# Block sums of the down projection's weights moved from VectorE to GpSimd, weight halves split in two blocks and started one panel later

## The chip, the core and the metric

The kernel runs on one core of a Trainium2 chip. A time is the device time of one execution in microseconds (us); the kernel before took 1661.82 us, the median of three runs (1661.21 to 1662.39). The engines are named as in the profile: PE is TensorE's matmul, PEld its weight load, DVE is VectorE, ACT is ScalarE, POOL is GpSimd and SP is the engine that issues the transfers. SBUF is the on-chip memory in which all operands lie, PSUM the banks into which PE writes.

## The reference

Two transformer layers run one after the other on x of 512 tokens by 1024 features, in float32: a gated linear attention layer and a hybrid layer (gated delta rule and sparse attention), each followed by an MLP. The change touches the two MLPs alone. Both compute

```
x = x + jnp.square(jax.nn.relu(h @ w1)) @ w2
```

with w1 of 1024 x 4096 (the up projection), w2 of 4096 x 1024 (the down projection) and h the normalised x.

## The kernel before, in words

Every float32 matmul is done as three: each operand is split into a high part that PE multiplies exactly (ACT's copy into a tile of type fp32r) and a low part, the rest (DVE's subtraction), and PE adds high x high, low x high and high x low in PSUM. So each weight block costs one ACT copy and one DVE subtraction before PE can use it.

An MLP is four groups (`GROUPS`) of 1024 hidden features. In a group PE first runs eight panels of the up projection (`pe_panel`, 24 matmuls each, lines 241 to 243, the weights in the tiles w_hi and w_lo). ACT takes each finished panel out of PSUM (line 1066), DVE squares it (line 1124) and forms sums and differences of hidden blocks (lines 1128 to 1134), and both split them (ACT lines 1074 to 1079, DVE line 1099). DVE also splits the weights of the panel after the next in each stage (`dve_split`, line 225).

Then comes the down projection of the group, done with seven block products in place of eight (`PRODUCTS`; a Strassen scheme on 2 x 2 blocks). Each product is cut in two halves along the hidden features, so there are 14 halves a group (`HALVES`). `pe_half` runs 12 matmuls a half, lines 997 to 999. Its weights are 128 x 1024 (two blocks `v` of 512): ACT copies them to d_hi (`act_w2_high`, line 1029), DVE subtracts to d_lo (`dve_w2_low`, line 1034). d_hi and d_lo have three buffers each. The weights of products 2, 3, 5 and 6 are not w2's own blocks but differences of them, which are formed in place in the tile `w2_raw` (it lies in the arena, and is named arena in the profile): `dve_w2_sum`, line 1052, eight instructions of 128 x 2 x 512 a group, two (one for each half `hf`) of each of four steps k:

- k = 0: b11 becomes b12 - b11, once the halves 0 and 1 are split; the halves 4 and 5 use it
- k = 1: b12 becomes b22 - b12; the halves 10 and 11 use it
- k = 2: b11 becomes b22 - b11, once the halves 4 and 5 are split; the halves 6 and 7 use it
- k = 3: b21 becomes b21 - b11; the halves 12 and 13 use it

Each engine's instructions run in the order in which its function writes them. Semaphores order the engines among one another: `w2_hi` counts ACT's copies, `w2_lo` DVE's low parts, `w2_t` the sums, `half_done` PE's halves. Before the change ACT and DVE treat half 0 in the stage of panel 4, half 1 in that of panel 5, half 2 in that of panel 6, and half 3 onward once the panels are over. DVE adds PE's results to the token rows (`add`, line 1113); this reads PSUM and SBUF.

POOL does nothing in either MLP. Elsewhere it does subtractions and products: line 231 in the sparse attention (a weight panel's low part, 128 x 1024), lines 813 to 834 in the first layer and lines 2507 to 2530 in the delta rule.

Of the kernel before, what the change touches and what calls it, by code (L numbers as in the profile page):

```python
# [16 lines left out]
F32 = mybir.dt.float32  # L17
F32R = mybir.dt.float32r
U32 = mybir.dt.uint32
ALU = mybir.AluOpType  # L20
# [4 lines left out]
SEQ, D, DFF = 512, 1024, 4096  # L25
# [74 lines left out]
def build(nc, t, out, const_square, const_wide, gb_rows):  # L100
    with ExitStack() as ctx:
# [843 lines left out]

        def w2_half(h):
            row, col = W2_AT[h // 2]
            return w2_raw[:, row + 2 * (h % 2):row + 2 * (h % 2) + 2, col * SEQ:(col + 1) * SEQ]

# [3 lines left out]
        def sp_mlp(sp, base, i, w1, w2):  # L953
# [5 lines left out]
            def down(g, hf, ks):  # L959
                n = GROUPS * i + g  # L960
                if g == 0:
                    sp.wait_ge(s["phase_done"], 8 * (i + 1))
                else:
                    sp.wait_ge(s["w2_lo"], HALVES * n - 1 + hf)
                for k in ks:
                    sp.dma_start(w2_raw[:, k, :], w2g[:, KT * g + k, :]).then_inc(w2_in[hf], 16)
# [15 lines left out]
        def pe_half(pe, i, n, h):  # L982
# [3 lines left out]
            pe.wait_ge(s["hid_lo"], 3 * (QT * n + 2 * hf + 1) + LO_AT[c])  # L986
            pe.wait_ge(s["w2_lo"], m + 1)
            for a in range(2):
                if hf == 0 and NS * n + BANK_READ[p][a] > 0:
                    pe.wait_ge(s["sum_r"], NS * n + BANK_READ[p][a])  # L990
                for v in range(2):
                    u = 2 * hf + v
                    first, end = hf == 0 and v == 0, hf == 1 and v == 1
                    tok = slice(a * P, (a + 1) * P)
                    left, left_lo = combos(i, 0, u, c, c + 1)[:, 0, tok], combos(i, 1, u, c, c + 1)[:, 0, tok]
                    o, right, right_lo = b[2 * pr + a][:], d_hi[m % 3][:, v], d_lo[m % 3][:, v]
                    pe.matmul(o, left, right, start=(new and first), stop=False, skip_group_check=True)  # L997
                    pe.matmul(o, left_lo, right, start=False, stop=False, skip_group_check=True)  # L998
                    last = pe.matmul(o, left, right_lo, start=False, stop=end, skip_group_check=True)  # L999
# [20 lines left out]
        def act_w2_high(act, n, h):  # L1020
# [6 lines left out]
            if m >= 3:  # L1027
                act.wait_ge(s["half_done"], m - 2)
            act.copy(d_hi[m % 3][:], w2_half(h)).then_inc(s["w2_hi"], 1)  # L1029

        def dve_w2_low(dve, n, h):
            m = HALVES * n + h
            dve.wait_ge(s["w2_hi"], m + 1)
            dve.tensor_tensor(d_lo[m % 3][:], w2_half(h), d_hi[m % 3][:].bitcast(F32), ALU.subtract).then_inc(s["w2_lo"], 1)  # L1034

        def dve_w2_sum(dve, n, k, hf):

            def block(row, col):
                return w2_raw[:, row + 2 * hf:row + 2 * hf + 2, col * SEQ:(col + 1) * SEQ]

            b11, b12, b21, b22 = block(0, 0), block(0, 1), block(QT, 0), block(QT, 1)
            if k == 0:
                dve.wait_ge(w2_in[hf], 16 * 4 * (n + 1))
                dve.wait_ge(s["w2_lo"], HALVES * n + hf + 1)
            elif k == 1:
                dve.wait_ge(s["w2_t"], 8 * n + hf + 1)
            elif k == 2:
                dve.wait_ge(s["w2_lo"], HALVES * n + 4 + hf + 1)
            else:
                dve.wait_ge(s["w2_t"], 8 * n + 4 + hf + 1)  # L1050
            o, left, right = ((b11, b12, b11), (b12, b22, b12), (b11, b22, b11), (b21, b21, b11))[k]
            dve.tensor_tensor(o, left, right, ALU.subtract).then_inc(s["w2_t"], 1)  # L1052

        def act_mlp(act, base, i):
            for g in range(GROUPS):
                n = GROUPS * i + g
                for j in range(KT):
# [22 lines left out]
                    if g == 0 and j in (2, 3):  # L1080
                        act_token_squares(act, i, j - 2)
                    if 4 <= j < 7:
                        act_w2_high(act, n, j - 4)
                for h in range(3, HALVES):
# [4 lines left out]
        def dve_mlp(dve, base, i):  # L1089
# [26 lines left out]
            for g in range(GROUPS):  # L1116
                n = GROUPS * i + g
                for j in range(KT):
# [23 lines left out]
                    if g == 0 and j == 4:  # L1142
                        dve_token_root(dve, i)
                    if 4 <= j < 7:
                        dve_w2_low(dve, n, j - 4)
                    if 5 <= j < 7:
                        dve_w2_sum(dve, n, 0, j - 5)
                if g == 0:
                    dve.wait_ge(s["tok_r"], 3 * (i + 1))
                    dve.wait_ge(s["xt_sb"], KT * (i + 1))  # L1150
                for hf in range(2):
                    dve_w2_sum(dve, n, 1, hf)
                for h in range(1, HALVES):
                    if h % 2 == 0:
                        add(n, h // 2 - 1, 1)
                    if 3 <= h + 2 < HALVES:
                        dve_w2_low(dve, n, h + 2)
                    if h in (2, 3):
                        dve_w2_sum(dve, n, 2, h - 2)
                    if h in (5, 6):  # L1160
                        dve_w2_sum(dve, n, 3, h - 5)
                    if h % 2 == 1 and h < HALVES - 1:
# [6 lines left out]
            if i == 0:  # L1169
                dve_back(dve, lambda a: add(GROUPS - 1, NP - 1, a))  # L1170


# [25 lines left out]
        def dve_gained(dve, k):  # L1198
# [6 lines left out]
            if k == 6:  # L1205
                dve.wait_ge(s["w2_lo"], HALVES * GROUPS)
            dve.tensor_tensor(quad_room(k, 1), xt[:, tt, j * SEQ:(j + 1) * SEQ], g_rep[:, j * SEQ:(j + 1) * SEQ],
# [1403 lines left out]
        def _(pool):  # L2611
            fence(pool, 1)
            pool_gla(pool)
            fence(pool, 2)
            pool_in1(pool)
            pool_att(pool)
            fence(pool, 3)
            pool_gdn(pool)
            fence(pool, 4)


# [20 lines left out]
```

## Time and profile before

| | us |
|---|---|
| median of three runs | 1661.82 |
| the profiled execution, its own time | 1662.39 |
| its span in the trace, first to last instruction | 1660.4 |
| PE busy | 1592.1 (96%) |
| DVE busy | 1168.2 (70%) |
| ACT busy | 762.6 (46%) |
| POOL busy | 221.5 (13%) |
| mean granted clock of TensorE | 0.987 of full speed |

The first MLP runs from about 290 to 640 us of the span, the second from about 1320 to its end. A row of the timeline gives start, duration, engine, line, operation, output and inputs, a count, and in brackets how long the engine had been idle and what ended that. Instructions of DVE, ACT and POOL overlap their successor by about 0.1 us, so a start-to-start distance is a little shorter than a duration. A busy share of PE near 100% says that nothing but a wait of PE's own can be won back, and that every wait that is added ahead of PE adds to the time.

### The profile page before, as it was taken

What the parts mean: (1) busy time and instruction counts of PE and PEld (TensorE: products, weight loads), DVE (VectorE), ACT (ScalarE), POOL (GpSimd) and SP (SyncE); (2) the same over time, 40 slices, a digit from 0 to 9 for tenths busy, and PEclk for the clock granted to TensorE, in tenths of its full rate; (3) what the DMA queues carried; (4) which work ended last, traced back from release to release, by engine and by line L of the source; (5) the groups of instructions that cost most, each with busy time, mean ns of one, the idle gap of its engine ahead of it and who ended that gap; (6) DMA issues with size and microseconds to landing.
All of it is one profiled execution on the core that took longest, in us unless ns stands there. A gap on an engine that the chain in (4) does not pass through costs nothing.

```text
span 1660.4 us, 24024 instructions
## 1 busy us (share of the span) xinstructions
PE 1592.1 (96%) x9298; PEld 1270.9 (77%) x9298; DVE 1168.2 (70%) x1773; ACT 762.6 (46%) x1166; POOL 221.5 (13%) x206
## 2 busy tenths in 40 slices
PE   6999989999999999999999999999999999999999
PEld 3777767878787877667667887878888887878787
DVE  5555544696969696788586758576685487777878
ACT  5455543644434346424554545363453362525243
POOL 0233340000000000133410501305031000000000
PEclk8999999999999999999999999999999999999999
DMA  4222212524141412223203123121320351414131
GB/s 146 77 64 65 77 39 78 194 64 133 57 147 42 155 32 70 64 72 81 66 1 101 53 64 85 44 77 40 89 64 24 108 175 64 139 64 140 64 102 51
DMA packets 197856, 135.85 MB, mean 82 GB/s; under 512 B 10667, under 2 KB 185276, under 8 KB 197748
## 3 DMA queue, kind: packets, MB, share of 16 engines
q1 hardware_dynamic: 197748, 134.36, 26.9%
q8 instruction: 74, 1.21, 0.3%
q14 instruction: 34, 0.28, 0.1%
HBM read 132.16 MB, written 2.18 MB: 81 GB/s over the span
## 4 chain that ended last, share of the span: by engine, by line
PE 69%; DVE 17%; issue 7%; ACT 4%; POOL 1%; DMA 1%; SPq 0%; ACTq 0%; DVEq 0%; POOLq 0%; PEldq 0%
PE bank L241 9%; PE bank L243 9%; PE bank L242 9%; PE bank L997 5%; PE bank L998 5%; PE bank L999 5%; PE bank L505 4%; PE bank L2007 4%; PE bank L507 3%; PE bank L506 3%; DVE w_lo L225 3%; DVE arena L1052 2%; DVE arena L2311 2%; DVE d_lo L1034 2%; ACT w_hi L221 1%
## 5 line engine op out<-in xcount | busy, mean ns | idle before, releaser
L225 DVE TENSOR_TENSOR w_lo<-raw,w_hi 128x1024 fp32r<-128x1024 f32 x154 | 192.6, 1251 | 86.1 <-ACT w_hi L221 85.5
L241 PE MATMUL bank<-m_hi,w_hi 128*128 128x512 f32 x592 | 235.1, 397 | 4.3 <-POOL w_lo L231 2.8
L242 PE MATMUL bank<-m_lo,w_hi 128*128 128x512 f32 x592 | 231.6, 391 | 0.0
L243 PE MATMUL bank<-m_hi,w_lo 128*128 128x512 f32 x592 | 231.6, 391 | 0.0
L221 ACT CAST w_hi<-raw 128x1024 fp32r<-128x1024 f32 x170 | 177.7, 1045 | 89.9 <-PE bank L243 55.9
L1029 ACT CAST d_hi<-arena 128x1024 fp32r<-128x1024 f32 x112 | 117.3, 1049 | 135.4 <-PE bank L999 89.2
L241 PE MATMUL bank<-h_hi,w_hi 128*128 128x512 f32 x368 | 147.4, 401 | 10.9 <-DVE h_lo L376 6.6
L1034 DVE TENSOR_TENSOR d_lo<-arena,d_hi 128x1024 fp32r<-128x1024 f32 x112 | 135.5, 1217 | 18.5 <-ACT d_hi L1029 18.5
L243 PE MATMUL bank<-h_hi,w_lo 128*128 128x512 f32 x368 | 145.5, 395 | 0.0
L242 PE MATMUL bank<-h_lo,w_hi 128*128 128x512 f32 x368 | 145.5, 395 | 0.0
L241 PEld LDWEIGHTS bank<-m_hi,w_hi 128*128 128x128 f32 x592 | 111.8, 189 | 30.6 <-POOL w_lo L231 3.2
L242 PEld LDWEIGHTS bank<-m_lo,w_hi 128*128 128x128 f32 x592 | 111.9, 189 | 23.7 <-issue 1.0
L243 PEld LDWEIGHTS bank<-m_hi,w_lo 128*128 128x128 f32 x592 | 111.8, 189 | 23.7
L1066 ACT ACTIVATE x<-bank 128x512 f32<-128x512 f32 x64 | 38.2, 597 | 180.2 <-PE bank L243 177.1
L1124 DVE TENSOR_TENSOR x<-x 128x512 f32<-128x512 f32 x64 | 44.1, 689 | 100.5 <-ACT x L1066 100.5
L1113 DVE SCALAR_TENSOR_TENSOR arena<-bank,cols,arena 128x512 f32<-128x512 f32 x128 | 90.0, 743 | 18.2 <-PE bank L999 18.2
L505 PE MATMUL bank<-m_hi,w_hi 128*128 128x512 f32 x208 | 93.2, 448 | 4.7 <-DVEq L275 4.2
L241 PEld LDWEIGHTS bank<-h_hi,w_hi 128*128 128x128 f32 x368 | 70.4, 191 | 31.2 <-issue 8.2
L2507 POOL TENSOR_TENSOR arena<-arena,half_masks 128x256 f32<-128x256 f32 x48 | 43.7, 931 | 310.9 <-DVE arena L2375 310.9
L507 PE MATMUL bank<-m_hi,w_lo 128*128 128x512 f32 x208 | 83.0, 399 | 0.0
L506 PE MATMUL bank<-m_lo,w_hi 128*128 128x512 f32 x208 | 82.7, 398 | 0.0
L243 PEld LDWEIGHTS bank<-h_hi,w_lo 128*128 128x128 f32 x368 | 70.3, 191 | 15.0
(327 smaller groups left out, 3363.1 us busy)
## 6 DMA issues: line engine op xcount, KB each, us to landing
raw<-in_w_in SPq DMA_DIRECT2D x64, 512.0 KB, 3.8
raw<-in_l_w_ff SPq DMA_DIRECT2D x32, 512.0 KB, 4.1
arena<-in_l_w_ff SPq DMA_DIRECT2D x32, 512.0 KB, 5.6
raw<-in_w_mlp_up SPq DMA_DIRECT2D x32, 512.0 KB, 4.1
arena<-in_w_mlp_down SPq DMA_DIRECT2D x32, 512.0 KB, 5.6
raw<-in_l_w_in SPq DMA_DIRECT2D x24, 512.0 KB, 3.8
raw<-in_l_w_out SPq DMA_DIRECT2D x8, 512.0 KB, 4.2
arena<-gb_rows SPq DMA_DIRECT2D x16, 256.0 KB, 4.8
```

The source lines that it names most:

```text
L221: act.copy(w_hi[q.par][:], raw[q.par][:]).then_inc(s["w_hi_ready"], 1)
L225: dve.tensor_tensor(w_lo[q.par][:], raw[q.par][:], w_hi[q.par][:].bitcast(F32), ALU.subtract).then_inc(s["w_ready"], 1)
L241: pe.matmul(g_bank[q.par][:], w_hi[q.par][:, k], hi[:, k], start=(k == 0), stop=False)
L242: pe.matmul(g_bank[q.par][:], w_hi[q.par][:, k], lo[:, k], start=False, stop=False)
L243: last = pe.matmul(g_bank[q.par][:], w_lo[q.par][:, k], hi[:, k], start=False, stop=(k == KT - 1))
L505: pe.matmul(g_bank[q.par][:], w_hi[q.par][:, k], hi[:, k], start=(k == 0), stop=False)
L506: pe.matmul(g_bank[q.par][:], w_hi[q.par][:, k], lo[:, k], start=False, stop=False)
L507: last = pe.matmul(g_bank[q.par][:], w_lo[q.par][:, k], hi[:, k], start=False, stop=(k == KT - 1))
L997: pe.matmul(o, left, right, start=(new and first), stop=False, skip_group_check=True)
L1029: act.copy(d_hi[m % 3][:], w2_half(h)).then_inc(s["w2_hi"], 1)
L1034: dve.tensor_tensor(d_lo[m % 3][:], w2_half(h), d_hi[m % 3][:].bitcast(F32), ALU.subtract).then_inc(s["w2_lo"], 1)
L1113: dve.scalar_tensor_tensor(y, b[2 * PRODUCTS[p][1] + a][:], r_tok[:, tt:tt + 1], y, ALU.mult, ALU.add).then_inc(s["sum_r"], 1)
```

## The change

It does four things. The four steps of block sums are written for POOL instead of DVE, in a new function `pool_mlp`, which waits for the same events. A half's weights are copied and subtracted in two instructions of 128 x 512 in place of one of 128 x 1024, on ACT and on DVE, and PE waits for each block by itself. The halves 0, 1 and 2 are treated in the stages of panels 5, 6 and 7 in place of 4, 5 and 6. The counts of `w2_lo` and `w2_hi` are doubled to match.

```diff
-        def w2_half(h):
+        def w2_block(h, u):
             row, col = W2_AT[h // 2]
-            return w2_raw[:, row + 2 * (h % 2):row + 2 * (h % 2) + 2, col * SEQ:(col + 1) * SEQ]
+            return w2_raw[:, row + u, col * SEQ:(col + 1) * SEQ]
...
-                    sp.wait_ge(s["w2_lo"], HALVES * n - 1 + hf)
+                    sp.wait_ge(s["w2_lo"], 2 * HALVES * n - 2 + 2 * hf)
...
-            pe.wait_ge(s["w2_lo"], m + 1)
             for a in range(2):
...
                 for v in range(2):
                     u = 2 * hf + v
+                    if a == 0:
+                        pe.wait_ge(s["w2_lo"], 2 * m + v + 1)
...
-            act.copy(d_hi[m % 3][:], w2_half(h)).then_inc(s["w2_hi"], 1)
+            for v in range(2):
+                act.copy(d_hi[m % 3][:, v], w2_block(h, 2 * hf + v)).then_inc(s["w2_hi"], 1)
...
-            dve.wait_ge(s["w2_hi"], m + 1)
-            dve.tensor_tensor(d_lo[m % 3][:], w2_half(h), d_hi[m % 3][:].bitcast(F32), ALU.subtract).then_inc(s["w2_lo"], 1)
+            for v in range(2):
+                dve.wait_ge(s["w2_hi"], 2 * m + v + 1)
+                dve.tensor_tensor(d_lo[m % 3][:, v], w2_block(h, 2 * (h % 2) + v), d_hi[m % 3][:, v].bitcast(F32),
+                                  ALU.subtract).then_inc(s["w2_lo"], 1)
...
-                    if 4 <= j < 7:
-                        act_w2_high(act, n, j - 4)
+                    if j >= 5:
+                        act_w2_high(act, n, j - 5)
...
-                    if 4 <= j < 7:
-                        dve_w2_low(dve, n, j - 4)
-                    if 5 <= j < 7:
-                        dve_w2_sum(dve, n, 0, j - 5)
+                    if j >= 5:
+                        dve_w2_low(dve, n, j - 5)
...
-                for hf in range(2):
-                    dve_w2_sum(dve, n, 1, hf)
...
-                    if h in (2, 3):
-                        dve_w2_sum(dve, n, 2, h - 2)
-                    if h in (5, 6):
-                        dve_w2_sum(dve, n, 3, h - 5)
...
+        def pool_mlp(pool, i):
+            for g in range(GROUPS):
+                n = GROUPS * i + g
+
+                def block(row, col, hf):
+                    return w2_raw[:, row + 2 * hf:row + 2 * hf + 2, col * SEQ:(col + 1) * SEQ]
+
+                for hf in range(2):
+                    pool.wait_ge(w2_in[hf], 16 * 4 * (n + 1))
+                    pool.wait_ge(s["w2_lo"], 2 * (HALVES * n + hf) + 2)
+                    pool.tensor_tensor(block(0, 0, hf), block(0, 1, hf), block(0, 0, hf), ALU.subtract).then_inc(s["w2_t"], 1)
+                for hf in range(2):
+                    pool.wait_ge(s["w2_t"], 8 * n + hf + 1)
+                    pool.tensor_tensor(block(0, 1, hf), block(QT, 1, hf), block(0, 1, hf), ALU.subtract).then_inc(s["w2_t"], 1)
+                for hf in range(2):
+                    pool.wait_ge(s["w2_lo"], 2 * (HALVES * n + 4 + hf) + 2)
+                    pool.tensor_tensor(block(0, 0, hf), block(QT, 1, hf), block(0, 0, hf), ALU.subtract).then_inc(s["w2_t"], 1)
+                for hf in range(2):
+                    pool.wait_ge(s["w2_t"], 8 * n + 4 + hf + 1)
+                    pool.tensor_tensor(block(QT, 0, hf), block(QT, 0, hf), block(0, 0, hf), ALU.subtract).then_inc(s["w2_t"], 1)
...
+            pool_mlp(pool, 0)
             pool_in1(pool)
...
             fence(pool, 4)
+            pool_mlp(pool, 1)
```

DVE's queue before, from the low part of half 2 (treated in the stage of panel 6) through the stage of panel 7 to the low part of half 3 and the first two additions of results. L1052 are the block sums, L1034 the low parts of w2, L225 that of the next panel's weights.

```order
L1034 TENSOR_TENSOR d_lo<-arena,d_hi 128x1024
L1052 TENSOR_TENSOR arena<-arena 128x2x512
L1124 TENSOR_TENSOR x<-x 128x512
L1130 TENSOR_TENSOR x<-x 128x256
L1132 TENSOR_TENSOR x<-x 128x256
L1134 TENSOR_TENSOR x<-x 128x256
L225 TENSOR_TENSOR w_lo<-raw,w_hi 128x1024
L1099 TENSOR_TENSOR m_lo<-x,m_hi 128x512
L1099 TENSOR_TENSOR e_lo<-x,e_hi 128x768
L1052 TENSOR_TENSOR arena<-arena 128x2x512 x2
L1034 TENSOR_TENSOR d_lo<-arena,d_hi 128x1024
L1113 SCALAR_TENSOR_TENSOR arena<-bank,cols,arena 128x512 x2
```

The same stretch of DVE's queue in the changed kernel. There L1037 is the low part of w2 by blocks, L1110 and L1116 to L1120 are the old L1124 and L1130 to L1134, L1085 the old L1099, and L1099 the old L1113.

```order
L1037 TENSOR_TENSOR d_lo<-arena,d_hi 128x512 x2
L1110 TENSOR_TENSOR x<-x 128x512
L1116 TENSOR_TENSOR x<-x 128x256
L1118 TENSOR_TENSOR x<-x 128x256
L1120 TENSOR_TENSOR x<-x 128x256
L225 TENSOR_TENSOR w_lo<-raw,w_hi 128x1024
L1085 TENSOR_TENSOR m_lo<-x,m_hi 128x512
L1085 TENSOR_TENSOR e_lo<-x,e_hi 128x768
L1037 TENSOR_TENSOR d_lo<-arena,d_hi 128x512 x4
L1099 SCALAR_TENSOR_TENSOR arena<-bank,cols,arena 128x512 x2
```

The first row is now half 1, and the four blocks at the end are the halves 2 and 3: half 2 has moved behind the whole stage of panel 7, and the sums are gone.

POOL's queue, at the point between the first layer's loop and the later phases: the first group of the first MLP in the changed kernel.

```order
 L804 REGISTER_ALU
 L804 COMPARE_AND_BRANCH
+L1160 TENSOR_TENSOR arena<-arena 128x2x512 x2
+L1163 TENSOR_TENSOR arena<-arena 128x2x512 x2
+L1166 TENSOR_TENSOR arena<-arena 128x2x512 x2
+L1169 TENSOR_TENSOR arena<-arena 128x2x512 x2
```

The eight sums stand behind one another on POOL, and nothing else stands between the groups; the queue was empty there before.

## Rows read from the trace of the kernel before

**Rows 1.** The page: busy time of each engine, its share of the span, instructions.

```profile
PE 1592.1 (96%) x9298; PEld 1270.9 (77%) x9298; DVE 1168.2 (70%) x1773; ACT 762.6 (46%) x1166; POOL 221.5 (13%) x206
```

**Rows 2.** Waits of PE over the span: in total us, times, longest us.

```profile
PE bank L997 <- DVE d_lo L1034: 12.0, 8, 1.6
PE bank L997 <- issue: 2.0, 1, 2.0
```

**Rows 3.** Timeline, PE, first group of the first MLP: start, duration, [idle before].

```profile
336.51 0.40 PE L997 MATMUL bank<-d_hi,m_hi 128*128 128x512 f32 x1
...
342.13 0.40 PE L997 MATMUL bank<-d_hi,m_hi 128*128 128x512 f32 x1
...
346.62 0.47 PE L997 MATMUL bank<-d_hi,m_hi 128*128 128x512 f32 x1 [1.59 <-DVE d_lo L1034]
```

**Rows 4.** Timeline, DVE, the same group.

```profile
326.46 0.69 DVE L1124 TENSOR_TENSOR x<-x 128x512 f32<-128x512 f32 x1 [0.47 <-ACT x L1066]
...
331.06 1.22 DVE L1034 TENSOR_TENSOR d_lo<-arena,d_hi 128x1024 fp32r<-128x1024 f32 x1
...
334.05 0.43 DVE L1128 TENSOR_TENSOR x<-x 128x256 f32<-128x256 f32 x1
...
335.52 0.68 DVE L1099 TENSOR_TENSOR m_lo<-x,m_hi 128x512 fp32r<-128x512 f32 x1
...
342.98 2.35 DVE L1052 TENSOR_TENSOR arena<-arena 128x1024 f32<-128x1024 f32 x2
345.25 1.22 DVE L1034 TENSOR_TENSOR d_lo<-arena,d_hi 128x1024 fp32r<-128x1024 f32 x1
```

**Rows 5.** Timeline, ACT, the same group.

```profile
336.71 0.60 ACT L1066 ACTIVATE x<-bank 128x512 f32<-128x512 f32 x1 [0.64 <-PE bank L243]
```

**Rows 6.** Timeline, POOL, in the first layer and in the sparse attention.

```profile
131.11 0.73 POOL L830 TENSOR_TENSOR arena<-arena 128x256 f32<-128x256 f32 x1
131.80 1.71 POOL L813 TENSOR_TENSOR arena<-arena 128x256 f32<-128x256 f32 x1
718.25 2.42 POOL L231 TENSOR_TENSOR w_lo<-raw,w_hi 128x1024 fp32r<-128x1024 f32 x1 [8.61 <-ACT w_hi L221]
724.25 2.35 POOL L231 TENSOR_TENSOR w_lo<-raw,w_hi 128x1024 fp32r<-128x1024 f32 x1
946.80 2.50 POOL L2525 TENSOR_TENSOR arena<-arena,masks 128x512 f32<-128x512 f32 x2
```

**Rows 7.** Timeline, DVE, at the same times.

```profile
131.25 1.67 DVE L225 TENSOR_TENSOR w_lo<-raw,w_hi 128x1024 fp32r<-128x1024 f32 x1 [2.44 <-ACT w_hi L221]
132.85 1.22 DVE L715 TENSOR_TENSOR arena<-arena 128x512 f32<-128x512 f32 x1
718.98 2.11 DVE L1734 TENSOR_TENSOR arena<-arena 128x384 f32<-128x384 f32 x1
724.50 2.65 DVE L1734 TENSOR_TENSOR arena<-arena 128x512 f32<-128x512 f32 x1
727.84 0.69 DVE L1734 TENSOR_TENSOR arena<-arena 128x512 f32<-128x512 f32 x1
948.20 0.69 DVE L2451 TENSOR_TENSOR arena<-arena,bank 128x512 f32<-128x512 f32 x1 [0.24 <-PE bank L2007]
```

**Rows 8.** Windows after a wait of PE: length, busy (count) by engine, granted clock, DMA.

```profile
744.00:746.00 2.00, 2.00 (x6) 1.52 (x5) 1.92 (x6) 0.00 (x0) 0.61 (x1) 0.50 0.87 228
748.00:750.00 2.00, 2.00 (x10) 1.61 (x9) 1.93 (x8) 0.00 (x0) 0.00 (x0) 0.92 0.00 0
```

**Rows 9.** Timeline, PE, the matmuls after that wait.

```profile
742.22 0.79 PE L241 MATMUL bank<-m_hi,w_hi 128*128 128x512 f32 x1 [2.77 <-POOL w_lo L231]
742.81 0.63 PE L242 MATMUL bank<-m_lo,w_hi 128*128 128x512 f32 x1
...
748.34 0.39 PE L243 MATMUL bank<-m_hi,w_lo 128*128 128x512 f32 x1
748.57 0.40 PE L241 MATMUL bank<-m_hi,w_hi 128*128 128x512 f32 x1
```

More of the change, by code:

```diff
@@ L1028, in act_w2_high @@
                 act.wait_ge(s["half_done"], m - 2)
-            act.copy(d_hi[m % 3][:], w2_half(h)).then_inc(s["w2_hi"], 1)
+            for v in range(2):
+                act.copy(d_hi[m % 3][:, v], w2_block(h, 2 * hf + v)).then_inc(s["w2_hi"], 1)
         def dve_w2_low(dve, n, h):
             m = HALVES * n + h
-            dve.wait_ge(s["w2_hi"], m + 1)
-            dve.tensor_tensor(d_lo[m % 3][:], w2_half(h), d_hi[m % 3][:].bitcast(F32), ALU.subtract).then_inc(s["w2_lo"], 1)
[L1036 to L1052, printed above, removed]
+            for v in range(2):
+                dve.wait_ge(s["w2_hi"], 2 * m + v + 1)
+                dve.tensor_tensor(d_lo[m % 3][:, v], w2_block(h, 2 * (h % 2) + v), d_hi[m % 3][:, v].bitcast(F32),
+                                  ALU.subtract).then_inc(s["w2_lo"], 1)
         def act_mlp(act, base, i):
@@ L1205, in dve_gained @@
             if k == 6:
-                dve.wait_ge(s["w2_lo"], HALVES * GROUPS)
+                dve.wait_ge(s["w2_lo"], 2 * HALVES * GROUPS)
             dve.tensor_tensor(quad_room(k, 1), xt[:, tt, j * SEQ:(j + 1) * SEQ], g_rep[:, j * SEQ:(j + 1) * SEQ],
```

## The prediction, made before the changed kernel was run

> **What bounds the kernel now.** Read the page's first part first: PE is busy for 1592.1 of 1660.4 us, 96% [rows 1], so the time is PE's work plus its waits, and an edit elsewhere matters only through a wait of PE. The waits of PE come second. In the two MLPs they are short: PE waits for DVE's low part of w2 (line 1034) eight times, 12.0 us in total, once in each of the 4 + 4 groups, and once 2.0 us at the end of the first MLP [rows 2]. All that the change can win is there: 14 us.
>
> The timeline of one group shows the cause. PE starts half 0 of the down projection at 336.51 and half 2 at 342.13, 2.81 us a half (12 matmuls, 0.234 us apart), and then sits idle for 1.59 us ahead of half 3, until 346.62 [rows 3]. DVE's low part of half 3 stands in its queue behind two block sums that begin at 342.98 and take 2.35 us together; it starts at 345.25, takes 1.22, and PE goes on 0.15 us after its end [rows 4]. DVE is late, and the sums are part of its work. That speaks for the change. But DVE's next pieces of work, the squares, differences and low parts, all read two operands in SBUF, and the question is what they do beside a POOL that does the same.
>
> **What POOL costs DVE.** In the MLPs POOL is idle, so the answer lies in other stages. A 128x1024 subtraction takes POOL 2.35 to 2.42 us [rows 6], DVE 1.22 [rows 4]. POOL's instruction at 724.25 ends at 726.60. DVE's 128x512 product is dispatched inside it, at 724.50, and takes 2.65 us where the same instruction takes 0.69 at 727.84: it did its work when POOL was done (726.60 - 0.14 + 0.69 = 727.15, its recorded end). The same at 718.98, inside POOL's instruction at 718.25: 2.11 us for an even shorter one of 128x384, which ends 0.42 past POOL [rows 6, 7]. It goes the other way too: POOL's 128x256 at 131.80 takes 1.71 where its neighbour takes 0.73, and ends 0.59 after DVE's L225; that L225 itself was held to 1.67 by POOL's instruction before, and DVE's next, at 132.85, waits for POOL again (1.22 for a 0.69 instruction). So the two take turns, one whole instruction each, even where both have the next one ready. A DVE instruction with one input in PSUM is not held: L2451 at 948.20 keeps its 0.69 beside a POOL pair that runs from 946.80 to 949.30 [rows 6, 7].
>
> The Trainium skill has this as a rule (SBUF — State Buffer, section "Who interferes with whom"): a DVE instruction with two SBUF inputs and a GpSimd instruction that reads SBUF exclude one another for the whole instruction, and the second to issue fully blocks. By that rule the sum below stands; by a view in which POOL's time is free it would be the 1652 us of the first rival. The trace agrees with the rule.
>
> One POOL sum therefore costs a waiting DVE 2.39 of POOL's own, less 0.14 at its end (as in the two sums above) and about as much at its start, where POOL gets the port ahead of the recorded end of DVE's instruction (132.92 - 0.14 + 0.73 = 133.51, the end of POOL's 1.71): 2.1 us. The sum that it replaces cost DVE 1.13 (start to start). The edit takes eight sums of 1.13 (9.0 us a group) off DVE and puts up to eight holds of 2.1 (17 us) on it, in the stretch where DVE is what PE waits for.
>
> **The walk through one group**, on the clock of [rows 3 to 5]. Steps from start to start are durations less 0.09 where nothing is waited for: 0.60 for 128x512 (0.68), 1.13 for 128x1024.
> - Stage of panel 5: the low part of half 0 starts at 331.06, now as two blocks of 0.60 (1.20 in place of 1.13: splitting costs 0.07 a half on DVE, about 0.1 on ACT, which has room). DVE dispatches the square of panel 6 at 332.26. The first POOL sum asks just after it and has the port from 332.8 to 335.1. DVE's next (0.43 long) waits: 2.1 us late.
> - Stage of panel 6: 335.1 + 0.34 + 1.13 + 0.60 + 1.20 (difference, w_lo, m_lo, two blocks of half 1) = 338.4 for the square of panel 7. ACT has had that panel ready since 336.71 + 0.60 = 337.3 [rows 5], so 1.0 of the 2.1 is left.
> - Stage of panel 7: from the square to the low part of w2 DVE needs 4.60 (326.46 to 331.06, the same seven instructions [rows 4]). Three POOL sums are ready behind half 1: the second of k = 0 and both of k = 1. They take three turns: 6.3. So the first block of half 2 starts at 338.4 + 4.6 + 6.3 = 349.3, ends at 350.0, and PE starts half 2 at 350.1. It was due at 342.13: 8.0 us of wait in place of 1.6.
> - Here the later start of the halves counts. Half 2's low part was done in stage 6 and now lies behind stage 7. Without POOL it would end at 337.34 + 4.60 + 0.69 = 342.6: a wait of 0.65.
> - Halves 4 to 7: low part of half 4 done at 354.3. Then the sums of k = 2 and k = 3, four in a row, take turns with the blocks of halves 5, 6 and 7. ACT's copy for half 6 follows the first of them (357.2); DVE's first block of half 6 waits for the second sum until 360.0, its second block for the third until 362.8, and is done at 363.5. PE starts half 6 on time at 361.3, but wants the second block at 362.0: 1.6 us. Half 7's first block waits for the fourth sum, and costs 0.7. DVE's additions are not held, since they read PSUM.
> - Later halves need sums that are long done, and SP's loads of the next w2 wait for the low parts of halves 12 and 13, which stay in time.
>
> A group waits 8.0 + 2.3 = 10.3 us. Eight are 82.4. The last group has no w_lo in its stages 6 and 7: less 1.1. The 12.0 of [rows 2] go; the 2.0 at the end of the first MLP I leave, as DVE is not ahead there. Sum: 82.4 - 1.1 - 12.0 = +69.3.
>
> **The clock.** After a wait of 2.77 us PE's granted clock was 0.50 (the 1.2 GHz level) from its restart until about 748: matmuls 0.63 long and 0.43 apart in place of 0.23 [rows 8, 9]. That is some 14 matmuls at 0.20 more, 2.7 us. A wait of 8 us should bring it on each time. About 2.3 of it falls ahead of the halves 6 and 7, where PE would wait anyway; 0.4 x 8 = 3 us remain. Bounds: 0, and the whole 8 x 2.7 = 22.
>
> Against its own profiled time of 1662.4 the sum is 1662.4 + 72 = 1734.7; against the median of 1661.8 it is 1734.
>
> **Bounds of the unknown.** No row shows POOL on a 128x2x512 view, nor DVE's 128x256 beside a 2.4 us hold. The nearest durations, 2.35 and 2.42, move a group's six effective holds by 0.3 at most: 2 us in all. If one of the three holds of stage 7 falls into a gap of DVE, a group costs 2.1 less, 17 in all. From below, with no hold at all, it is the first rival.
>
> **Rivals.**
> - No conflict (the other side: faster). POOL's sums run beside DVE. Then half 2 waits 0.65 in seven groups, 4.6 in total, and 14.0 us of waits go: -9.4, 1652. It decides if a 128x256 DVE instruction keeps its 0.43 while a POOL sum runs. For it: POOL has 2.4 us of room for each sum and PE needs none before half 4. Against it: every DVE row with two SBUF inputs in [rows 7]. 7%.
> - DVE keeps the port while it has instructions queued, and POOL gets only gaps. For it: POOL's 1.71 shows that it can be held. Against it: DVE's 1.22 just after. One hold less ahead of half 2: 72 - 17, 1717. 10%.
> - The clock falls and its loss isn't covered, because slow halves free ACT's and DVE's buffers late: +19 on the forecast, 1753. 9%.
> - The waits added and removed cancel, within 0.2% (3.3 us, about what this kernel's measurement can tell from no change): it would need holds of 1.1, not 2.1. 2%.
>
> **How the numbers follow.** Forecast 1734, chance 72%, with 1722 to 1745 as its own spread. The range 1708 to 1752 takes in the second rival and most of the clock's bound, and leaves out the first. Faster by over 0.2%: 7%. Within: 2%. Slower: 91%.
>
> **What would show it.** PE's waits for the low part of w2: about 8 us once a group, and 1 to 2 us at the second block of half 6. DVE: the 128x256 differences of the last panel's stage at 2.5 us in place of 0.43, three in a row. POOL: sums of 2.4 to 2.8 us. A mean granted clock near 0.97 in place of 0.987. Wrong would be: differences at 0.43 beside POOL's sums, or waits of PE at half 3 or 4, which would mean that the sums themselves come late.

## The result

The changed kernel takes 1727.87 us (median of four runs, 1726.03 to 1728.57) against 1661.51 for the kernel before in the same session. The ratio is 1.0399, with a 95% interval of 1.0381 to 1.0417: 66 us slower. The forecast was 1734, the range 1708 to 1752.

The first part of the page, to be held against [rows 1]:

```profile
PE 1609.2 (93%) x9298; PEld 1281.7 (74%) x9298; DVE 1217.7 (70%) x1821; ACT 771.1 (45%) x1278; POOL 388.1 (22%) x270
```

POOL has 167 us more, as the 64 sums would make at 2.6 us each. DVE should have become lighter by 64 sums of 1.2, 78 us, and is 50 us heavier: an instruction that is held counts as busy. PE has 17 us more for the same 9298 matmuls, which goes with the clock (mean granted clock 0.968 against 0.987). PE's waits, against [rows 2]:

```profile
PE bank L998 <- DVE d_lo L1037: 64.4, 13, 7.7
```

The 14 us of waits, 12.0 of them for DVE's low part of w2 and 2.0 listed under issue, have become 64, all for that low part. Where it comes from is read in one group. These are the timelines of DVE, POOL and PE in the first group of the first MLP, as in [rows 3, 4]; this execution reaches the group 1.8 us earlier on its own clock (PE starts half 0 at 334.7, not 336.5). First DVE:

```profile
330.42 0.68 DVE L1110 TENSOR_TENSOR x<-x 128x512 f32<-128x512 f32 x1
331.13 2.50 DVE L1114 TENSOR_TENSOR x<-x 128x256 f32<-128x256 f32 x1
...
336.50 0.68 DVE L1110 TENSOR_TENSOR x<-x 128x512 f32<-128x512 f32 x1
337.21 2.52 DVE L1116 TENSOR_TENSOR x<-x 128x256 f32<-128x256 f32 x1
339.76 2.47 DVE L1118 TENSOR_TENSOR x<-x 128x256 f32<-128x256 f32 x1
342.26 2.45 DVE L1120 TENSOR_TENSOR x<-x 128x256 f32<-128x256 f32 x1
...
347.24 2.48 DVE L1037 TENSOR_TENSOR d_lo<-arena,d_hi 128x512 fp32r<-128x512 f32 x4
349.65 1.40 DVE L1099 SCALAR_TENSOR_TENSOR arena<-bank,cols,arena 128x512 f32<-128x512 f32 x2
...
355.81 1.40 DVE L1099 SCALAR_TENSOR_TENSOR arena<-bank,cols,arena 128x512 f32<-128x512 f32 x2
357.12 8.02 DVE L1037 TENSOR_TENSOR d_lo<-arena,d_hi 128x512 fp32r<-128x512 f32 x4
```

POOL:

```profile
330.67 2.68 POOL L1160 TENSOR_TENSOR arena<-arena 128x1024 f32<-128x1024 f32 x1 [96.11 <-DVE d_lo L1037]
336.72 2.73 POOL L1160 TENSOR_TENSOR arena<-arena 128x1024 f32<-128x1024 f32 x1 [3.37 <-DVE d_lo L1037]
339.40 5.03 POOL L1163 TENSOR_TENSOR arena<-arena 128x1024 f32<-128x1024 f32 x2
...
355.96 2.40 POOL L1166 TENSOR_TENSOR arena<-arena 128x1024 f32<-128x1024 f32 x1 [1.23 <-DVE d_lo L1037]
358.33 5.67 POOL L1169 TENSOR_TENSOR arena<-arena 128x1024 f32<-128x1024 f32 x2
```

PE:

```profile
348.07 0.76 PE L998 MATMUL bank<-d_hi,m_hi 128*128 128x512 f32 x1 [7.63 <-DVE d_lo L1037]
...
364.69 0.47 PE L998 MATMUL bank<-d_hi,e_hi 128*128 128x512 f32 x1 [0.43 <-DVE d_lo L1037]
```

The reader should look at DVE's three differences from 337.21 on. Before, they took 0.43 us each; now 2.45 to 2.52, and each begins as a POOL sum is running and ends as it gives way. Between 337.2 and 344.7 DVE does 1.3 us of work. The additions (L1099), one of whose operands is in PSUM, are not held: two take 1.40 at 349.65, where POOL is idle, and 1.40 at 355.81, beside POOL's sum of 355.96. The four blocks of 128x512 at 357.12 take 8.02 us, where four such blocks take 2.48 at 347.24, beside an idle POOL.

The clock, in windows as in [rows 8] (the granted clock is the third number from the end):

```profile
342.00:346.00 4.00, 0.00 (x0) 0.00 (x0) 3.97 (x4) 1.25 (x2) 2.43 (x1) 0.96 0.00 0
346.00:350.00 4.00, 1.93 (x5) 1.58 (x6) 4.00 (x7) 2.69 (x6) 0.00 (x0) 0.50 0.45 131
350.00:352.00 2.00, 2.00 (x6) 1.56 (x5) 2.00 (x4) 0.00 (x0) 0.00 (x0) 0.50 0.00 0
354.00:356.00 2.00, 2.00 (x11) 1.59 (x9) 2.00 (x3) 0.35 (x1) 0.77 (x2) 1.00 0.00 0
```

PE restarts at 348.07 at half its clock, after 7.63 us of idling, and has it back by about 353.

### The profile page after: what moved, and what is told of

Read it like the earlier page. It is cut to its first block, busy times and chain, and to the rows that moved or that the text cites. A ratio compares the mean times of both kernels' runs of the same rounds, so it can differ in the third digit from the quotient of the medians.

```text
span 1727.3 us, 24247 instructions
## 1 busy us (share of the span) xinstructions
PE 1609.2 (93%) x9298; PEld 1281.7 (74%) x9298; DVE 1217.7 (70%) x1821; ACT 771.1 (45%) x1278; POOL 388.1 (22%) x270
## 3 DMA queue, kind: packets, MB, share of 16 engines
q8 instruction: 74, 1.21, 0.3%
## 4 chain that ended last, share of the span: by engine, by line
PE 65%; DVE 21%; issue 7%; ACT 4%; POOL 1%; DMA 1%; SPq 0%; PEldq 0%; POOLq 0%; ACTq 0%; DVEq 0%; PEld 0%
PE bank L241 9%; PE bank L243 9%; PE bank L242 9%; PE bank L998 5%; PE bank L999 4%; PE bank L1000 4%; PE bank L2007 4%; PE bank L505 3%; DVE d_lo L1037 3%; PE bank L507 3%; PE bank L506 3%; DVE w_lo L225 3%; DVE arena L2311 2%; DVE x L1116 1%; DVE x L1118 1%
## 5 line engine op out<-in xcount | busy, mean ns | idle before, releaser
L225 DVE TENSOR_TENSOR w_lo<-raw,w_hi 128x1024 fp32r<-128x1024 f32 x154 | 192.8, 1253 | 84.8 <-ACT w_hi L221 84.2
L243 PE MATMUL bank<-m_hi,w_lo 128*128 128x512 f32 x592 | 231.1, 390 | 0.0
L242 PE MATMUL bank<-m_lo,w_hi 128*128 128x512 f32 x592 | 230.9, 390 | 0.0
L1037 DVE TENSOR_TENSOR d_lo<-arena,d_hi 128x512 fp32r<-128x512 f32 x224 | 189.8, 897 | 27.9 <-ACT d_hi L1031 27.9
L1031 ACT CAST d_hi<-arena 128x512 fp32r<-128x512 f32 x224 | 125.9, 617 | 141.4 <-PE bank L1000 138.0
L1160 POOL TENSOR_TENSOR arena<-arena 128x1024 f32<-128x1024 f32 x16 | 43.4, 2710 | 590.0 <-DVE d_lo L1037 590.0
L1110 DVE TENSOR_TENSOR x<-x 128x512 f32<-128x512 f32 x64 | 44.1, 690 | 109.5 <-ACT x L1052 109.5
L1052 ACT ACTIVATE x<-bank 128x512 f32<-128x512 f32 x64 | 38.2, 596 | 181.3 <-PE bank L243 178.2
L1099 DVE SCALAR_TENSOR_TENSOR arena<-bank,cols,arena 128x512 f32<-128x512 f32 x128 | 90.7, 741 | 21.5 <-PE bank L1000 21.1
L998 PE MATMUL bank<-d_hi,m_hi 128*128 128x512 f32 x128 | 54.8, 428 | 30.6 <-DVE d_lo L1037 30.6
L998 PE MATMUL bank<-d_hi,h_hi 128*128 128x512 f32 x128 | 54.8, 428 | 29.6 <-DVE d_lo L1037 29.6
```

Source lines behind the costliest of these rows:

```text
L225: dve.tensor_tensor(w_lo[q.par][:], raw[q.par][:], w_hi[q.par][:].bitcast(F32), ALU.subtract).then_inc(s["w_ready"], 1)
L242: pe.matmul(g_bank[q.par][:], w_hi[q.par][:, k], lo[:, k], start=False, stop=False)
L243: last = pe.matmul(g_bank[q.par][:], w_lo[q.par][:, k], hi[:, k], start=False, stop=(k == KT - 1))
L1031: act.copy(d_hi[m % 3][:, v], w2_block(h, 2 * hf + v)).then_inc(s["w2_hi"], 1)
L1037: dve.tensor_tensor(d_lo[m % 3][:, v], w2_block(h, 2 * (h % 2) + v), d_hi[m % 3][:, v].bitcast(F32), ALU.subtract).then_inc(s["w2_lo"], 1)
L1099: dve.scalar_tensor_tensor(y, b[2 * PRODUCTS[p][1] + a][:], r_tok[:, tt:tt + 1], y, ALU.mult, ALU.add).then_inc(s["sum_r"], 1)
```

## The experiments

Eleven runs, in three sessions of four, four and three; the ratio of each is to the kernel before in its own session.

| kernel | sums | blocks | one panel later | us | ratio (95%) |
|---|---|---|---|---|---|
| the change | POOL | yes | yes | 1727.87 | 1.0399 (1.0381 to 1.0417) |
| sums_on_dve | DVE | yes | yes | 1671.67 | 1.0061 (1.0045 to 1.0078) |
| pool_only | POOL | no | no | 1699.89 | 1.0233 (1.0216 to 1.0251) |
| blocks_only | DVE | yes | no | 1656.43 | 0.9978 (0.9969 to 0.9987) |
| shift_only | DVE | no | yes | 1673.19 | 1.0087 (1.0069 to 1.0105) |
| pool_k1_late | POOL, other order | yes | yes | 1722.27 | 1.0383 (1.0365 to 1.0400) |
| filler | POOL | yes | yes | 1725.11 | 1.0403 (1.0386 to 1.0421) |
| writes_only | POOL, memsets | yes | yes | 1646.68 | 0.9914 (0.9897 to 0.9930) |
| pool_copy | POOL, copies | yes | yes | 1669.50 | 1.0057 (1.0037 to 1.0077) |
| late_k1 | DVE, k = 1 late | no | no | 1645.67 | 0.9901 (0.9884 to 0.9917) |
| late_k1_blocks | DVE, k = 1 late | yes | no | 1643.85 | 0.9906 (0.9891 to 0.9921) |

### Is it the port, or the schedule?

The theory, called the port theory in what was expected, is that POOL's sums and DVE's instructions with two inputs in SBUF exclude one another. The rival is that the schedule costs the time: later starts, split instructions, sums that come late. The sharpest test leaves the schedule as it is and takes only POOL's reading away.

**writes_only**

```diff
-                    pool.tensor_tensor(block(0, 0, hf), block(0, 1, hf), block(0, 0, hf), ALU.subtract).then_inc(s["w2_t"], 1)
+                    pool.memset(block(0, 0, hf), 0.0).then_inc(s["w2_t"], 1)
```

and so for the other three sums. The kernel leaves the sums out, so its result is not the reference's; PE, ACT and DVE run the same instructions.

> The changed kernel with POOL's eight block sums a group replaced by eight memsets of the same 128x2x512 blocks: same place, same waits, same semaphores, but POOL reads nothing (so products 2, 3, 5 and 6 use wrong weights; PE, ACT and DVE do the same instructions). Port theory (POOL and DVE's two-input instructions take turns): without POOL reads nothing is held, DVE's 128x256 differences are back at 0.43 us, PE's wait ahead of half 2 falls from 7.6 to about 0.65 us, and the time is that of the first rival, 1650 to 1656 us. Schedule theory (the later start of the halves, the splitting and sums that come late cost the time): the waits stay at 6 us or more and the time stays above 1710. Between them, if a writing POOL instruction also holds DVE: a memset is shorter than a sum, so 1665 to 1700.

Measured: 1646.68 us, 0.9914. DVE's stage of panel 7, from the timeline of this run:

```profile
336.28 0.42 DVE L1116 TENSOR_TENSOR x<-x 128x256 f32<-128x256 f32 x1
336.74 0.42 DVE L1118 TENSOR_TENSOR x<-x 128x256 f32<-128x256 f32 x1
337.20 0.42 DVE L1120 TENSOR_TENSOR x<-x 128x256 f32<-128x256 f32 x1
...
340.15 2.49 DVE L1037 TENSOR_TENSOR d_lo<-arena,d_hi 128x512 fp32r<-128x512 f32 x4
```

POOL in the same stretch:

```profile
334.68 0.95 POOL L1160 MEMSET arena<- 128x1024 f32 x1 [3.02 <-DVE d_lo L1037]
335.58 1.85 POOL L1163 MEMSET arena<- 128x1024 f32 x2
```

POOL works beside all three differences (beside the start of the last), and they take 0.42. PE's waits for DVE's low part are 3.7 us in seven pieces of at most 0.6, and half 2 starts 0.63 late: the 0.65 of the walk without POOL. So the waits, the places and the lateness of the halves are not the cause. A memset is shorter than a sum, 0.96 against 2.4, so this run alone doesn't exclude that sums come late; the changed kernel's trace does: the sums for the halves 4 and 5 are done at 339.45, and ACT copies half 4 at 347.56. Only in two of the eight groups does ACT wait for a sum at all, 1.7 us ahead of its copy for half 7, and PE waits 0.53 and 0.56 ahead of half 7 there, against 0.43 and 0.54 in two groups without that. Nor does it show what a long write would do; but an instruction held for 0.96 would show at 336.28, and none is. The time came out 3.3 us under the range that was given. Part of this is that a wait that goes is worth more than its length, as told under late_k1; another part is that the 2.0 us at the end of the first MLP went too.

**pool_copy**

```diff
-                    pool.tensor_tensor(block(0, 0, hf), block(0, 1, hf), block(0, 0, hf), ALU.subtract).then_inc(s["w2_t"], 1)
+                    pool.tensor_copy(block(0, 0, hf), block(0, 1, hf)).then_inc(s["w2_t"], 1)
```

and the other three in the same way, each from another block than it writes. This kernel too leaves the sums out.

> The changed kernel with POOL's eight subtractions a group replaced by copies of one SBUF block (same places, waits and semaphores; products 2, 3, 5 and 6 use other weights). It tells whether it is POOL's reading that holds DVE: writing alone did not. If reading does, DVE's 128x256 differences are held for the length of the copy: with a copy of about 1 to 1.3 us (a memset took 0.96) three holds of 0.8 to 1.1 ahead of half 2, so a wait of 3.5 to 4.5 us a group: 1670 to 1695. If only two inputs on both sides collide: no hold, 1645 to 1652.

Measured: 1669.50 us, 1.0057. The same stretch of DVE:

```profile
334.80 1.43 DVE L1110 TENSOR_TENSOR x<-x 128x512 f32<-128x512 f32 x1 [0.28 <-ACT x L1052]
336.27 1.15 DVE L1116 TENSOR_TENSOR x<-x 128x256 f32<-128x256 f32 x1
337.45 1.14 DVE L1118 TENSOR_TENSOR x<-x 128x256 f32<-128x256 f32 x1
338.63 0.43 DVE L1120 TENSOR_TENSOR x<-x 128x256 f32<-128x256 f32 x1
```

And of POOL:

```profile
334.65 1.05 POOL L1160 COPY arena<-arena 128x1024 f32<-128x1024 f32 x1 [3.35 <-DVE d_lo L1037]
335.63 2.69 POOL L1163 COPY arena<-arena 128x1024 f32<-128x1024 f32 x2
```

A copy of 1.05 us, hardly longer than the memset, holds DVE: 1.15 in place of 0.43 and 1.43 in place of 0.69, 0.7 us for each of three. PE's waits are 20.6 us in eight, 2.6 a group. The sum of the walk with a hold of 0.72: 0.65 + 3 x 0.72 = 2.8. The expected wait was 3.5 to 4.5 us, from holds of 0.8 to 1.1, and the time is just under its range for it. In four of the eight groups the wait is followed by six to eight matmuls at the lower clock, and a group takes 86.7 to 86.9 us there, 85.3 otherwise. The price follows the length of the POOL instruction, and it is its reading that collides; one input is enough. The Trainium skill states just this split (SBUF — State Buffer, section "Who interferes with whom"): a DVE instruction with two SBUF inputs contends with a GpSimd instruction that reads SBUF, not with one that only writes. The trace agrees, with 0.42, 1.15 and 2.5 us for the same difference beside a memset, a copy and a sum.

### One part at a time

**sums_on_dve**

```diff
+                    if 5 <= j < 7:
+                        dve_w2_sum(dve, n, 0, j - 5)
...
-            pool_mlp(pool, 0)
...
-            pool_mlp(pool, 1)
```

with the steps k = 1 to 3 also back at their places in DVE's queue.

> The changed kernel with the eight block sums back on DVE, at their old places in its queue; blocks and the later start stay. Port theory: the 66 us are gone except for what the later start costs: half 2 waits about 0.65, half 3 about 1.8 as its low part stands behind the sums of k = 1, a wait of some 0.3 ahead of half 6: 2.8 a group against 1.6 before, so 1667 to 1671 us. Schedule theory: at least half of the loss stays, above 1695.

Measured: 1671.67 us, 1.0061, 0.7 us above the range that was given. PE waits 20.1 us in 17 for DVE's low part. So 56 of the 66 us are the sums' place on POOL.

**pool_only**

```diff
-                        dve_w2_sum(dve, n, 0, j - 5)
...
+            pool_mlp(pool, 0)
...
+            pool_mlp(pool, 1)
```

on the kernel before, the other steps removed from DVE likewise.

> The kernel before with the sums on POOL and nothing else (whole halves of 128x1024, started in the stages of panels 4, 5 and 6). Port theory: POOL's holds now fall into the stages of panels 5, 6 and 7 too, but the low part of half 2 lies ahead of stage 7, so PE waits at half 1 (for the hidden values' low part) and at halves 3, 6, 7, 8: some 6 to 7 us a group in place of 1.6: 1695 to 1710 us, better than the whole change. Schedule theory: without the later start and the splitting the sums on POOL are free: 1650 to 1665.

Measured: 1699.89 us, 1.0233. PE's waits for DVE in the down projection, by line:

```profile
PE bank L997 <- DVE m_lo L1099: 12.6, 4, 3.3
PE bank L997 <- DVE h_lo L1099: 9.5, 3, 3.4
PE bank L997 <- DVE d_lo L1034: 5.9, 10, 2.1
```

DVE's stage of panel 6 in the first group:

```profile
331.23 2.50 DVE L1128 TENSOR_TENSOR x<-x 128x256 f32<-128x256 f32 x1
333.65 3.43 DVE L225 TENSOR_TENSOR w_lo<-raw,w_hi 128x1024 fp32r<-128x1024 f32 x1
337.00 2.82 DVE L1099 TENSOR_TENSOR m_lo<-x,m_hi 128x512 fp32r<-128x512 f32 x1
```

Three holds fall here as well, one stage earlier, and PE now waits for another thing, the low part of the hidden values: at half 1, about 3 us in seven of the eight groups. In the kernel before, m_lo was done at 336.20 (335.52 + 0.68) and half 1 starts at 339.32 (half 0's 336.51 + 2.81): 3.1 us of room, which swallow half of three holds of 2.1. The sums on POOL cost 39 us on the old schedule and 56 on the new one. With the later start three holds stand ahead of half 2's low part, which has no such room.

**blocks_only**

```diff
-                    if j >= 5:
-                        act_w2_high(act, n, j - 5)
+                    if 4 <= j < 7:
+                        act_w2_high(act, n, j - 4)
```

(this against the changed kernel; DVE's calls likewise, and the sums back on DVE)

> The kernel before with one part of the change: each half's weights split in two instructions of 128x512 on ACT and DVE, and PE waits by block. Sums on DVE, halves 0 to 2 in the stages of panels 4 to 6. DVE pays 0.07 us more a half, but PE can start half 3 when its first block is done, 0.6 us earlier: the wait of 1.6 ahead of half 3 falls to about 1.2, that ahead of half 6 grows to 0.3. -1 to -4 against before: 1657 to 1660 us. If splitting were what costs in the change, above 1664.

Measured: 1656.43 us, 0.9978 (0.9969 to 0.9987). Splitting alone is a gain of 4 us: PE's waits for DVE's low part are 11.9 us in 16, that ahead of half 3 is 1.21 in place of 1.59, and PE's start on a first block is worth more than the 0.07 us a half that DVE pays. In the traces the MLPs are only 2.0 us shorter; where the other 2 us come from stays open.

**shift_only**

```diff
-                    if 4 <= j < 7:
-                        act_w2_high(act, n, j - 4)
+                    if j >= 5:
+                        act_w2_high(act, n, j - 5)
```

on the kernel before, DVE's calls likewise.

> The kernel before with one part of the change: halves 0, 1 and 2 treated in the stages of panels 5, 6 and 7 in place of 4, 5 and 6; sums on DVE, whole halves. Half 2's low part then ends after stage 7, at 337.3 + 4.6 + 1.22 in the group of rows 3 and 4, and needs two stages' sums ahead of it: waits of about 1.2 ahead of half 2 and 1.7 ahead of half 3 in place of 1.6: +10, 1669 to 1674 us. If the later start costs nothing, 1661.

Measured: 1673.19 us, 1.0087. The later start is a loss of 14 us, more than the 10 that were given, though within the range in us, as the kernel before took 2 us less on the chip of this run (1659.07). Half 2's low part stands behind stage 7 now. PE waits 2.4 to 2.5 us ahead of half 2 and up to 0.4 ahead of half 3 (1.8 and 0.4 in the last group), where 1.2 and 1.7 were expected: the same sum, but in four of the eight groups the one longer wait is followed by seven or eight matmuls at the lower clock, and these groups are 0.7 us longer. That is about 3 of the 4 us.

### How many holds, and where

**pool_k1_late**

```diff
-        W2_T = {2: 0, 5: 2, 3: 4, 6: 6}
+        W2_T = {2: 0, 3: 2, 5: 4, 6: 6}
```

with `pool_mlp`'s loops in the order k = 0, 2, 1, 3.

> The changed kernel with POOL's order of sums k = 0, 2, 1, 3 in place of 0, 1, 2, 3 (W2_T renumbered): the two sums of k = 1 no longer run in the stage of panel 7 but after those of k = 2. A dose test of the hold. Port theory at 2.1 us a hold: two holds fewer ahead of half 2, so PE's wait there falls from 7.6 to about 3.5 us; the two sums then hold DVE around halves 6 to 9, which gives back up to 2.8 us a group. Sum: 1715 to 1723 us against 1727.9. If only the existence of POOL's work mattered and not where it falls, the time stays at 1728; if the sums of k = 1 cost nothing later on, 1694.

Measured: 1722.27 us, 1.0383; its median lies in the expected range, but the interval of its ratio overlaps the change's (1.0365 to 1.0400 against 1.0381 to 1.0417), so no more than a small gain can be claimed. The timelines say where it went. DVE:

```profile
336.67 2.50 DVE L1116 TENSOR_TENSOR x<-x 128x256 f32<-128x256 f32 x1
339.20 0.42 DVE L1118 TENSOR_TENSOR x<-x 128x256 f32<-128x256 f32 x1
...
352.49 10.21 DVE L1037 TENSOR_TENSOR d_lo<-arena,d_hi 128x512 fp32r<-128x512 f32 x4
```

POOL:

```profile
353.69 5.68 POOL L1166 TENSOR_TENSOR arena<-arena 128x1024 f32<-128x1024 f32 x2
359.33 5.63 POOL L1169 TENSOR_TENSOR arena<-arena 128x1024 f32<-128x1024 f32 x2
```

One hold is left in stage 7, and PE's wait ahead of half 2 is 3.6 in place of 7.7 us, as two holds fewer should give. But the two sums now stand in the next stretch, where four blocks take 10.21 us: all four are held (1.79, 2.90, 2.89 and 2.86 us). PE now waits 1.75 us at the second block of half 7 and 0.6 ahead of half 8. A group takes 91.8 us where the change's takes 93.1, so moving the holds pays little.

**filler**

```diff
+                    if h == 2:
+                        q = up_panel(base, g, 6)
+                        pe.wait_ge(bank_free[q.par], q.k + 2)
+                        for f in range(28):
+                            pe.matmul(g_bank[q.par][:], lay_in[i][0][:, f % KT, 0:P], lay_in[i][0][:, f % KT],
+                                      start=True, stop=True)
```

> The changed kernel with 28 matmuls of PE (6.4 us) into a free bank ahead of half 2, whose result nobody reads: they lie inside the 7.6 us wait, so that PE isn't idle and its clock doesn't fall. It measures what the lower clock costs. My account: the clock loses 2.6 us a group, of which 1.9 would otherwise be waits ahead of the halves 6 and 7 (the wait ahead of half 6 grows from 0.4 to 1.6 us or so): 8 x 0.7, so 1719 to 1725 us. If the whole loss is on the path: 8 x 2.6, 1707. If the clock falls all the same, no gain: 1728 or more.

Measured: 1725.11 us, 1.0403 (1.0386 to 1.0421), with a mean granted clock of 0.991 in the profiled execution: the clock did not fall. PE's restart ahead of half 2, and its wait inside half 6, from the timeline:

```profile
348.55 0.47 PE L998 MATMUL bank<-d_hi,m_hi 128*128 128x512 f32 x1 [1.35 <-DVE d_lo L1043]
...
361.96 0.50 PE L998 MATMUL bank<-d_hi,e_hi 128*128 128x512 f32 x1 [1.35 <-DVE d_lo L1043]
```

The ratio is that of the change: they differ by 0.0004, and each is known to within 0.0018, so the lower clock costs at most some 0.2% here, though it slows 9 to 14 matmuls in a group of the change (21 in one). The gain of 3 to 9 us that was expected does not show in the timed runs, though their median lies at the edge of its range in us. In the one profiled execution of each, from half 0 of the first group to the last matmul of the second MLP, it is 1382.8 against 1389.0 us, and 3.3 of these 6 us lie in the MLPs. What is excluded is that the whole loss is on the path (1707).

Where the loss is covered can be read too. When PE is fast it waits three times, 3.2 us together in the first group: 1.35 is what the fillers leave of the wait ahead of half 2, 1.35 stands at the second block of half 6, and 0.55 ahead of half 7. From half 2 to half 7 PE loses 2.3 us to these waits; in the change it loses 2.6 on the same way, most of it to the clock.

### A version that beats both

**late_k1**

```diff
-        W2_T = {2: 0, 5: 2, 3: 4, 6: 6}
+        W2_T = {2: 0, 3: 2, 6: 4, 5: 6}
...
-                for hf in range(2):
-                    dve_w2_sum(dve, n, 1, hf)
...
+                    if h in (7, 8):
+                        dve_w2_sum(dve, n, 1, h - 7)
```

on the kernel before, with the wait of k = 3 renumbered.

> A version meant to be better than both: the kernel before, POOL idle, with DVE's two sums of k = 1 moved from ahead of half 3's low part to behind the low parts of halves 9 and 10 (W2_T renumbered, nothing else). The wait of 1.6 us ahead of half 3 came from 2.3 us of these sums in DVE's queue; without them half 3's low part ends at 344.2 in the group of rows 3 and 4, before PE wants it at 344.9. DVE has slack from half 9 on. Expected: 7 of 8 waits gone, the end of the first MLP a little worse or equal: -9 to -14, 1648 to 1652 us. Rival: the wait moves to halves 9 to 11, and the time stays at 1660 to 1663.

Measured: 1645.67 us, 0.9901. DVE's timeline, against the end of [rows 4]:

```profile
340.90 0.95 DVE L1099 TENSOR_TENSOR e_lo<-x,e_hi 128x768 fp32r<-128x768 f32 x1
341.77 1.22 DVE L1034 TENSOR_TENSOR d_lo<-arena,d_hi 128x1024 fp32r<-128x1024 f32 x1
```

Half 3's low part follows straight behind e_lo, and PE's waits in the down projections are 2.2 us in two, both at the end of the first MLP. The gain is more than the waits that are gone, 11.8 us: a group takes 82.5 us from one half 0 to the next, where it took 84.4, so 1.9 each. 1.59 of this is the wait as the timeline gives it. It is counted from the recorded end of the last matmul of half 2 in the kernel before, at 345.02, to the first row of half 3 in [rows 3], at 346.62:

```profile
344.63 0.39 PE L999 MATMUL bank<-d_lo,m_hi 128*128 128x512 f32 x1
```

But matmuls overlap in the record, and without a wait the next would have started 0.23 after 344.63, at 344.86: PE lost 1.76. Behind the wait the second matmul followed 0.30 after the first in place of 0.23, another 0.07. The last 0.1 a group stays open. In the two traces the MLPs are 6.3 and 7.2 us shorter, 13.5 together; the rest of the 15 to 16 lies outside them and is not explained. Both this kernel and writes_only came out under the ranges that were worked out from waits alone.

> late_k1 once more, beside late_k1_blocks on one chip: -14 to -17 against before, as in its first run.

This is the same kernel, run again. Measured: 1645.38 us, 0.9908 (0.9893 to 0.9923), 15.0 us under the kernel before, against 15.6 in its first run.

**late_k1_blocks**

> late_k1 with the change's splitting into blocks on top. No wait is left in seven of eight groups that an earlier first block could shorten, so it should equal late_k1 within 1.5 us. If blocks help in the last group of the first MLP, where late_k1 has 2.2 us of waits, up to 2 less.

Its edit is that of late_k1 on blocks_only. Measured: 1643.85 us, 0.9906 (0.9891 to 0.9921): the same as late_k1, as expected.

## The prediction, point by point

- **The price of a hold, 2.1 us.** Shown: the differences take 2.45 to 2.52 in place of 0.43, so 2.0 to 2.1 each. pool_copy and writes_only show that it comes with POOL's reading, and the copy's shorter hold that it goes by the length of POOL's instruction.
- **Stages 5 and 6.** Predicted for the square of panel 7: 338.4, which is 336.6 on this execution's clock. Measured 336.50. The square of panel 6: 332.26, so 330.4; measured 330.42.
- **Stage 7.** Three holds: shown. Half 2 was to start at 350.1 (348.3); it started at 348.07, 7.8 us behind the pace of half 1 (the idle time in the row, 7.63, is counted from the recorded end of a matmul), where 8.0 were given. From the square at 336.50 to half 2's low part at 347.24 it is 10.7 us, where 4.6 + 6.3 = 10.9 were given. This term was 0.2 a group too large.
- **Halves 4 to 7.** The order of turns was as walked: half 4's low part was to be done at 354.3 (352.5), measured 352.25; half 7's first block at about 366.3 (364.5), measured by PE's restart at 364.69. But the step that half 6 starts on time and then waits 1 to 2 us at its second block missed: PE doesn't wait in half 6 at all, since it came there 2.0 us late by its clock (half 2 took 4.88 us in place of 2.81), and waits 0.43 us ahead of half 7. In four of the eight groups it is 0.43 to 0.56 there; in the other four more matmuls are slow, and it is nothing. Either way, half 7 starts 10.3 to 10.4 us behind the pace of half 0 in each group that has a w_lo in its last stages. The two terms of 2.3 and 0.4 were meant to share this; together they gave 2.7, and 10.35 - 7.78 = 2.6 was measured. filler shows the 2.3 by itself: with the clock up, PE waits 1.35 at the second block of half 6 and 0.55 ahead of half 7, and loses 2.3 from half 2 to half 7.
- **The last groups.** The 2.0 us at the end of the first MLP were to stay: 2.09 measured. The last group of all, without w_lo in its stages 6 and 7, was to wait 1.1 less, 6.9: it waits 6.60.
- **The sum.** A group takes 93.1 us (334.7 to 427.8) where it took 84.4: 8.7, against 8.0 + 2.7 - 1.6 = 9.1 predicted. The measured terms are 7.8 + 2.6 - 1.8 = 8.6. The last one was mis-sized: the old wait of 1.6 was taken by its idle time, while the PE time that it cost was 1.8 (see late_k1). From the first half 0 to the start of the last matmul of the down projection the first MLP is 35.9 us longer and the second 34.1 (298.2 to 334.1, 293.1 to 327.2), 70.0 together; 72.3 were predicted. In these 70.0 the last group of the first MLP has 10.0, 1.3 more than the others: behind its wait of 2.09 seven more matmuls ran at the lower clock, which the prediction did not count. The other 3 us of the 6 by which the forecast was high lie outside the MLPs, where nothing was changed: the two profiled executions differ there by that much, 1.8 of it ahead of the first group, which the kernel before reached at 336.5 and every other profiled kernel here at 332.1 to 335.5. The prediction had left this open in its range only.
- **The clock.** Mean 0.968, near 0.97 was said. The fall after each wait of 7.6 us is shown. Of its possible 22 us, 3 were said to count; filler bears out that it is little: its traces have 3.3 us in the MLPs, and its timed runs can't tell 3 from 0.
- **The later start and the splitting.** The prediction priced them inside the walk alone, as 0.65 a group for the wait that the start leaves and 0.07 a half for splitting; it gave no price for them by themselves. They are +14 and -4 us on the kernel before, +10 together. The walk does let PE start on a first block (half 2 at 350.1), but it names no gain for that: the only price given to the splitting is a cost of 0.07 a half, and alone it is a gain of 4 us. That step missed.
- **The rivals.** The first, no conflict, was given 1652; writes_only is that case, with 1647. The second, that DVE keeps its turn while it has instructions queued, is excluded by three holds in a row. The third, that the clock's loss isn't covered, is excluded in its full size by filler, and by the time itself: 1728 against its 1753.

## What to carry to other kernels

Before elementwise work is moved from DVE to an idle POOL, look in the trace for a place where both already run: a DVE instruction with two SBUF inputs waited here for a whole POOL instruction that reads SBUF, and a 2.4 us sum that relieved DVE of 1.1 us cost it 2.1. Count the room as well: three holds cost PE 3 us where the result had 3.1 us to spare, and 7.8 where it had none. Count the holds in the stretch of DVE's queue that ends at what PE waits for. And where an engine is late by less than the length of something in its queue that nobody needs yet, move that instruction behind: two sums moved by some six halves won 15 us, with no new engine.

## What the runs showed of the hardware

- DVE and POOL take strict turns where both have the next instruction ready: DVE gets one instruction between two POOL sums, even one of 0.43 us, and then waits for 2.1 again (L1116, L1118 and L1120 above).
- One SBUF input on POOL's side is enough for the conflict (the copy); an instruction that only writes, the memset, makes none. POOL needs 2.4 us for a sum of 128x1024, 1.05 for a copy and 0.96 for a memset.
- A wait of PE costs more than the idle time in its row, since a matmul's record of 0.39 us overlaps the next, 0.23 later: 1.59 us of idle time put the next half 1.76 late, and the slow first step made it 1.83. Of the 1.9 us by which a group became shorter without it, 0.1 is left open.
- After waits of 7.6 us the granted clock was 0.50, the lower of TensorE's two levels (1.2 GHz), and it was up again 4 to 6 us after the restart. After waits of 2.4 to 2.8 us it fell in four cases of seven, in shift_only and in pool_copy alike.
